# A diffusion step with an expert layer on one core: the matmuls of an expert's left-over tokens, one group behind every weight chunk instead of two behind every second one

### What does this kernel compute?

```python
D_FF = 2816
N_EXPERTS = 8
TOP_K = 2
def swiglu(x, w_gu, w_d):
    g, u = jnp.split(x @ w_gu, 2, axis=-1)
    return (jax.nn.silu(g) * u) @ w_d

def moe_swiglu(x, w_router, w_gu, w_d):
    t = x.reshape(-1, D_MODEL)
    ...
    for e in range(N_EXPERTS):
        out = out + combine[:, e:e + 1] * swiglu(t, w_gu[e], w_d[e])
    return out.reshape(x.shape)
```

### What was edited?

In gate/up, `rest` of the chunks 2b+2 and 2b+3 was called together after the first half of block b; now chunk 2b+2 is called after the first half and chunk 2b+3 after the second half, ahead of the transposes. In the down projection `rest` of the chunks q+2 and q+3 was called after each even q; now chunk q+2 is called after every q. Chunks 0 and 1 are handled as before. `rest` does nothing for an index beyond the expert's last chunk.

```diff
--- before.py
+++ after.py
@@ -1943,9 +1943,8 @@
                                 pe.wait_ge(s_pack, k)
                             ins = rest_gate_up(k, k - 1, h)
                         pe_done(ins)
-                        if quarter and h == 0:
-                            rest(k, k - 1, 2 * b + 2)
-                            rest(k, k - 1, 2 * b + 3)
+                        if quarter:
+                            rest(k, k - 1, 2 * b + h + 2)
                         if h == 0 and middle is not None:
                             middle(b)
                     if b and banks_free is not None:
@@ -2048,9 +2047,8 @@
                         pe.wait_ge(s_ye, NT * e if t else NT * (e - 1) + 1)
 
                 def between(q):
-                    if quarter and q % 2 == 0:
+                    if quarter:
                         rest(e + 1, e, N_GU + q + 2)
-                        rest(e + 1, e, N_GU + q + 3)
                     if e < NE - 1 and 2 <= q < 2 + KT:
                         if q < 4:
                             pe.wait_ge(s_hlo, (e + 2) * 2 * GU_B)
```

### Where does the old version spend its time?

How to read it: one execution, slowest core, us unless ns; L and a number is a source line. 1 busy time by engine, 2 the same in 40 slices (tenths; PEclk the granted TensorE clock), 3 DMA queues, 4 the chain that set the end, 5 groups by cost and what they waited for, 6 DMA issues and landing times.

```text
span 1675.6 us, 25104 instructions
## 1 busy us (share of the span) xinstructions
PE 1587.4 (95%) x10246; PEld 1237.4 (74%) x10246; DVE 1068.9 (64%) x1204; ACT 899.4 (54%) x1106; POOL 161.7 (10%) x180
## 2 busy tenths in 40 slices
PE   5899989999999899989999999999999999999994
PEld 2577767777777677867887887878887777777772
DVE  2436574333332635667988989888998866665665
ACT  2435453222322544546777777777777755554553
POOL 2400000000000400003020020202002020002001
PEclk9999999999999899999999999999999999999998
DMA  9973325766673563236999999999999987778771
GB/s 333 311 266 124 93 87 158 245 215 219 214 267 133 157 212 103 87 110 209 362 371 350 381 349 381 348 362 364 350 387 348 367 282 249 242 258 262 245 281 66
DMA packets 296685, 425.06 MB, mean 254 GB/s; under 512 B 21986, under 2 KB 226786, under 8 KB 296448
## 3 DMA queue, kind: packets, MB, share of 16 engines
q1 hardware_dynamic: 282368, 397.99, 70.3%
q0 software_dynamic: 13056, 22.71, 4.5%
q10 hardware_dynamic: 1136, 2.64, 0.4%
HBM read 418.56 MB, written 22.41 MB: 263 GB/s over the span
## 4 chain that ended last, share of the span: by engine, by line
PE 85%; DVE 5%; DMA 4%; SPq 3%; issue 1%; ACT 1%; DVEq 0%; POOL 0%; POOLq 0%; ACTq 0%
PE ps L1501 24%; PE ps L1503 22%; PE ps L1502 22%; SPq L490 3%; PE ps L1882 3%; PE ps L1545 2%; DMA raw<-in_w_moe_gu_dram 2%; PE ps L1857 2%; DVE wlo L1009 1%; PE ps L1902 1%; PE ps L2038 1%; PE ps L1568 1%; PE ps L1525 1%; DMA raw<-in_w_ada_dram 1%; ACT whi L706 1%
## 5 line engine op out<-in xcount | busy, mean ns | idle before, releaser
L1009 DVE TENSOR_TENSOR wlo<-raw,whi 128x2048 fp32r<-128x2048 f32 x327 | 745.6, 2291 | 320.4 <-ACT whi L706 236.0
L706 ACT ACTIVATE whi<-raw 128x2048 fp32r<-128x2048 f32 x327 | 626.8, 1919 | 354.7 <-DMA raw<-in_w_ffn_gu_dram 119.1
L1501 PE MATMUL ps<-whi,xhi 128*128 128x512 f32 (+1 forms) x1352 | 546.2, 404 | 13.2 <-DVE wlo L1009 8.1
L1503 PE MATMUL ps<-whi,xlo 128*128 128x512 f32 (+1 forms) x1352 | 525.4, 389 | 0.0
L1502 PE MATMUL ps<-wlo,xhi 128*128 128x512 f32 (+1 forms) x1352 | 524.9, 388 | 0.0
L1501 PEld LDWEIGHTS ps<-whi,xhi 128*128 128x128 f32 x1352 | 256.1, 189 | 89.1 <-issue 21.0
L1503 PEld LDWEIGHTS ps<-whi,xlo 128*128 128x128 f32 x1352 | 255.9, 189 | 54.0
L1502 PEld LDWEIGHTS ps<-wlo,xhi 128*128 128x128 f32 x1352 | 256.7, 190 | 45.8 <-issue 0.5
L1501 PE MATMUL ps<-whi,hhi 128*128 128x512 f32 x484 | 197.0, 407 | 2.6 <-DVE wlo L1009 2.6
L1503 PE MATMUL ps<-whi,hlo 128*128 128x512 f32 x484 | 190.1, 393 | 0.0
L1502 PE MATMUL ps<-wlo,hhi 128*128 128x512 f32 x484 | 189.8, 392 | 0.0
(11 more groups left out here) (235 smaller groups left out, 1106.5 us busy)
## 6 DMA issues: line engine op xcount, KB each, us to landing
raw<-in_w_moe_gu_dram SPq DMA_DIRECT2D x352, 512.0 KB
raw<-in_w_moe_d_dram SPq DMA_DIRECT2D x176, 512.0 KB
raw<-in_w_ada_dram SPq DMA_DIRECT2D x96, 512.0 KB
raw<-in_w_in_dram SPq DMA_DIRECT2D x44, 512.0 KB
raw<-in_w_ffn_gu_dram SPq DMA_DIRECT2D x44, 512.0 KB
raw<-in_w_ffn_d_dram SPq DMA_DIRECT2D x22, 512.0 KB
raw<-in_w_out_dram SPq DMA_DIRECT2D x16, 512.0 KB
bias<-rpb_rows POOLq DMA_DIRECT2D x32, 96.0 KB, 5.1
```

Source lines behind the costliest of these rows:

```text
L706: act.activation(whi[m % SPL][:, :], raw[n % RING][:, :], ACT.Copy).then_inc(s_hi, 1)
L1009: dve.tensor_tensor(wlo[n % RING][:, :], raw[n % RING][:, :], whi[NTH[n] % SPL][:, :].bitcast(F32), ALU.subtract).then_inc(s_lo, 1)
L1501: pe.matmul(out, a_hi, w_hi, start=start, stop=False)
L1503: return pe.matmul(out, a_lo, w_hi, start=False, stop=stop)
```

### How long did it take before?

| | before |
|---|---|
| device time, median of 3 | 1679.04 us (1677.33 to 1680.38) |
| the profiled execution: its time, its span | 1677.33 us, 1675.6 us |
| PE busy | 1587.4 us (95%) |
| DVE busy | 1068.9 us (64%) |
| ACT busy | 899.4 us (54%) |
| DMA | 425.06 MB, mean 254 GB/s |
| rest matmuls of gate/up (L1882), of the down projection (L1902) | first starts 1367.9 us and 1458.2 us, last starts 1595.9 us and 1643.1 us |

### Did it help?

Run time went up by 0.55%.

The changed kernel takes 1688.72 us (median of 6, 1686.8 to 1690.12) against 1677.3 us for the kernel before, timed beside it (median of 6, 1673.08 to 1680.38). The ratio is 1.0055 (95% interval 1.0043 to 1.0068), so it is slower by about 9.2 us. The ratio takes in all 18 executions of the changed kernel on record, whose mean is 1686.7 us; that is why it gives less than the 11.4 us between the two medians. The profiled execution took 1687.93 us, its span is 1686.2 us at a mean granted clock of 0.983, the same as before.

What follows compares the result with a forecast made beforehand. The prediction took TensorE's own instruction stream as the limit. Added crossings of 6.0 us in gate/up and 2.0 us in the down projection made +8 us, rounded down a little, giving 1686.5 us, range 1682.0 to 1690.0.

Steps and rivals of the forecast that it cites:

- That TensorE was the limit, and that only its own stream counted: Gate/up of the two tile-and-a-quarter experts: TensorE busy 80.00 of 80.00 us, so moving waits on other engines gains nothing.
- The price of a crossing in gate/up: Gate/up blocks 1 to 10 of two experts: 20 new crossings followed by transposes, about 0.3 us each, 6.0 us.
- the 0.38 us that it found for a whole pair: Gate/up before the change: a pair cost 2.08 us, its 64 matmuls 1.70 us, leaving about 0.38 us as crossing.
- The price in the down projection: Down projection: four new crossings in each of two experts, 8 at 0.25 us, 2.0 us.
- Its reading of the pair of the down projection: Down projection before the change: 32 matmuls take 1.60 us, 1.86 us pass until the transposes, so at least 0.26 us crossing.
- The late release of the odd chunk: VectorE's later split of the odd chunk ends at 3.55 us, within 3.8 us of TensorE work, so it costs little.
- block 0 is free: Gate/up block 0: no new crossing, as its odd chunk already ends in rest matmuls, so nothing was added for it.

### Why was the prediction right in its direction and size, and what it missed?

**The main cause.** The change adds crossings on TensorE, the engine that is never idle in this stretch, between wide matmuls (128 x 128 weights, 512 columns) and narrow ones (128 x 32 weights in four column groups). Nothing else of the kernel has to change for the loss: with one more crossing per gate/up block and every buffer released at the old time or earlier, the kernel was slower by a ratio of 1.0034 (1.0021 to 1.0046) and the block took 9.02 instead of 8.63 us. With the buffer released one main chunk later but TensorE's order untouched, the ratio was 0.9989 and the block 8.63 us. With the whole change but no semaphore wait ahead of the moved group it was 1.0058 and the block 8.89 us, as with the change itself (1.0055). So it is neither the buffer release nor the wait instructions, but the change of matmul shape in the stream. The 28 added crossings cost 8.4 us by the traces, 5.4 in gate/up and 3.0 in the down projection; the rest, about 2 us, is a hole in the stream at the second expert's start.

That it is the shape, and not just an interruption or the plain f32 type, can be read in the kernel before, where transposes of full width (128 x 128) stand between wide matmuls:

```profile
1479.97 0.39 PE L1503 MATMUL ps<-whi,hlo 128*128 128x512 f32 x1
1480.21 0.49 PE L2038 MATMUL ps<-ident,hx 128*128 128x128 f32 x3
1480.45 0.48 PE L1501 MATMUL ps<-whi,hhi 128*128 128x512 f32 x1
1480.77 0.39 PE L1502 MATMUL ps<-wlo,hhi 128*128 128x512 f32 x1
```

They start 0.23 to 0.24 us behind the last wide matmul, no later than another wide one would, and the three of them take 0.24 us until the next wide one starts. Three plain f32 matmuls of full width in other parts of that kernel (gate_m and gate_f with selb, 512 columns) also start 0.23 us behind a wide one, while the narrow groups always start 0.32 us behind. The first wide matmul behind the transposes is slow too (0.48 us, the second 0.32 us later), so that part comes with any interruption of the wide stream and not with the shape. What only the narrow shape has is the later start, and 0.15 us that a group takes until the next instruction beyond its own matmuls (1.01 us for 32 of them 0.027 us apart).

**That TensorE was the limit, and that only its own stream counted.** Held. It was busy for 80.00 of 80.00 us before and 79.99 after, at a granted clock of 1.00 (2.4 GHz) in both.

**The price of a crossing in gate/up.** The prediction took 0.3 us for each of 20 crossings that transposes follow, a little less than the 0.38 us that it found for a whole pair beyond its matmuls. Measured, nine blocks took 80.06 instead of 77.62 us, 0.27 us a crossing, so 20 of them cost 5.4 us, not 6.0. The parts can be read from the starts: 0.32 instead of 0.23 us going in (+0.09), two groups of 1.01 us instead of a pair of 1.88 us (+0.14), and 0.26 instead of 0.20 us between the first transposes (+0.06), 0.29 us together. Where wide matmuls follow the added group instead, a first wide matmul of 0.50 us with the second 0.33 us behind it, 0.10 us more than in an undisturbed chunk, comes on top; behind transposes it stood before the change already. The Trainium skill, "TensorEngine Tiling (Array Packing)", section Key Properties, says that changing the tiling mode, not just the tile, drains TensorE. By that rule the cost goes with the number of switches and not with waits or buffers, and the runs agree: each added crossing cost 0.27 us where transposes follow and 0.39 to 0.44 us where wide matmuls follow, with the waits and the buffer release as they were or not. The traces show the lost time at the edges, not a drain itself.

**The price in the down projection.** The prediction took 0.25 us for each of 8 crossings, 2.0 us. With the down projection changed alone the kernel was slower by a ratio of 1.0018 (1.0008 to 1.0028), and the stretch grew by 1.23 us in the first expert and 1.76 us in the second, 3.0 us in all. The term was too small by a third. In the first expert transposes of the next expert's tokens follow three of the four added groups, at 0.27 us each, and wide matmuls the other one, at 0.42 us. The second is the last expert and has no such transposes, so wide matmuls follow all four, at 0.44 us each; some hundredths of that lie in the chunk behind, whose matmuls start 0.23 to 0.24 us apart. The forecast used one price for all eight. Its reading of the pair of the down projection (32 matmuls 1.60 us, 0.26 us left of 1.86) can't be had with the 0.27 us of latency that it names, which gives 1.71 and 0.15 us; the trace has these matmuls 0.050 us apart, so 1.60 and 0.26 us are right.

**The late release of the odd chunk.** VectorE can split the odd chunk only when its narrow group is done, which is now one main chunk later. The prediction set 3.55 us of VectorE's chain against 3.8 us of TensorE work and expected next to nothing. Held, by the run with the late release alone, 0.9989 (0.9978 to 1.0000), and by the changed kernel, where each split ended 2.4 us before the wide chunk that uses it. There TensorE's weight loads waited for VectorE's gate times up product only twice, 0.9 us together, in block 1 of each expert, and most of that is the 0.35 us that each narrow group shows anyway.

**The step that failed: block 0 is free.** The prediction put block 0 at nothing since no crossing is added there. That none is added held. But the odd group now lengthens the narrow burst behind the second main chunk from 64 to 96 matmuls, and in the second expert that burst runs into holes: in the four kernels with this order it took 4.2 to 4.3 us from its first start to its last, against 2.56 us in the first expert. With block 0 alone changed, the second expert's start took 20.61 us instead of 18.79, with the same gaps of the "issue" kind in the trace. Over the eight traces, the four kernels with this order in block 0 took 20.6 to 21.2 us there, the four without it 18.7 to 19.2 us. Less the 0.2 us of one crossing where there is one, that is about 1.8 to 2.1 us that the forecast lacked. The first expert's start shows no such step (16.9 to 18.9 us over all traces, in no order with the change). Why the instructions come too slowly was not settled. The holes come in long runs of short matmuls after TensorE has branched to a new expert's code (in the kernel before the branches are at 1504.0 to 1504.4 us, the first hole some 9 us later). The Trainium skill, "Runtime: NRT & Kernel Launch", section Instruction fetch mechanics, says that a taken branch out of the current window forces a fetch before execution can go on; that would fit the place, but no run here separates it from other causes.

**Why the sum was still near.** Gate/up was forecast 0.6 us too high, the down projection 1.0 us too low, and about 2 us at the start were missing: 5.4 + 3.0 + 2.1 = 10.5 us. The two traces differ by 10.1 us in this stretch, since the first expert's start, which scatters, came out 0.25 us shorter; the timed ratio says 9.2 us. The forecast of +7.5 us stayed below all of these, and that it stayed within 2 us of the timed loss is in part luck, as two of its errors are of opposite sign.

### What carries over to other kernels?

On a TensorE that is never idle, small matmuls of another shape are cheapest in one run: here each extra switch from wide to narrow cost 0.27 to 0.44 us, as much as 10 to 16 of the gate/up narrow matmuls (0.027 us apart). Spreading such work evenly over the stream looks smoother for the engines that wait for it, but here none of them set the pace, as TensorE's busy time in that stretch told (80.00 of 80.00 us); that it pays where one does was not tried. The price of a switch can be read before any change from the starts on both sides of one existing group, but one price isn't enough: look at what follows the group, and look separately at long runs of short instructions near a branch.

### What did the runs show that was not expected?

- A burst of narrow matmuls can starve: in the second expert's start TensorE's matmuls came in handfuls about 0.72 us apart, against 0.027 us from one to the next in an undisturbed burst, with no operand missing. In the expert of that start, the kernel before has such gaps only in the first burst (128 matmuls, 6.1 us from the first start to the last). The second burst, of 64, passed without one in three of the four kernels that have it (1.68 us) and lost 0.46 us in the fourth, the one with the late release alone; of 96, it lost 1.6 to 1.7 us in all four, in gaps that begin near its 60th matmul.
- A crossing has an after-effect. With three wide matmuls between two narrow groups the added crossing cost 0.39 us a block, against 0.32 us reckoned from its edges; the wide matmuls behind the second group start 0.23 to 0.24 us apart instead of 0.23.
- Full-width f32 instructions between wide matmuls cost nothing going in (0.23 us behind the last wide one), narrow ones 0.09 us (0.32 us behind).
